# Second expert layer: block transposes, product and gate multiplication on VectorE, and another order of TensorE's sweeps

## What was changed

- VectorE does the two transposes, in blocks of 32 x 32 from SBUF to SBUF, the product of silu(gate) with up (read from PSUM) and the multiplication with the gate vector (read from PSUM). TensorE's transposes and ScalarE's copies behind them are gone, and GpSimd only gathers.
- A partition holds other rows of each weight matrix (8q + 2j + i in place of 256j + 2p + i), to fit the block transposes; it still reads 8 KB in a piece.
- ScalarE copies weight groups 0, 1, 6 and 7 and VectorE the other eight, in bursts at fixed places between units; each expert has at least two units.
- TensorE's loop goes gate of u+1, down of u, up of u+1.

```diff
@@ TensorE
-                with pe.Fori(2, rest) as u:
-                    up(place(u + 1))
-                    turn_x(u + 2)
-                    later = place(u + 2)
-                    down(u, place(u))
-                    turn_g(u + 1)
-                    gate(u + 2, later)
+                with pe.Fori(1, final) as u:
+                    later = place(u + 1)
+                    gate(u + 1, later)
+                    down(u, place(u))
+                    up(u + 1, later)
...
+                def gate(u, e4):
+                    pe.wait_ge(un["xT"], u + 1)
+                    pe.wait_ge(un["hid"], u)
+                    sweep(0, e4, 0, uxT, un["gu"])
+                def up(u, e4):
+                    pe.wait_ge(un["pr"], u)
+                    sweep(1, e4, 4, uxT, un["gu"])
+                def down(u, e4):
+                    pe.wait_ge(un["gT"], u + 1)
+                    pe.wait_ge(un["ye"], u + 1)
+                    sweep(6, e4, 8, ugT, un["w2"])
@@ ScalarE
+                    with act.Fori(before + 1, last + 1) as u:
+                        unit(u)                       # store of the unit before last, silu
+                    weights(e + 1, last, (0, 1, 6, 7))
@@ VectorE
+                def turned_x(u):
+                    v.wait_ge(un["gu"], u * 8)        # the up sweep of unit u-1 is done
...
+                        v.wait_ge(un["x"], u * 16 + 16)
+                    turned(uxT, ux).then_inc(un["xT"], 1)
+                def product(u):
+                    v.wait_ge(un["hid"], u + 1)
+                    v.wait_ge(un["gu"], u * 8 + 8)
...
+                    v.tensor_tensor(ugg, us0, ps[:, 1, 0:256], ALU.mult).then_inc(un["pr"], 1)
+                def turned_g(u):
+                    v.wait_ge(un["pr"], u + 1)
+                    v.wait_ge(un["w2"], u * 4 + 4)
+                    turned(ugT, ugg).then_inc(un["gT"], 1)
+                def gated_before(u):
+                    v.wait_ge(un["w2"], u * 4 + 4)
...
+                    v.tensor_tensor(uyy[:, bass.ds(((u + 1) & 1) * 256, 256)], ps[:, 6, 0:256], ugate, ALU.mult).then_inc(un["ye"], 1)
+                def first_half(u):
+                    turned_x(u + 1)
+                    product(u)
+                def second_half(u):
+                    turned_g(u)
+                    gated_before(u)
...
+                with v.Fori(1, NX - 1) as e:
+                    before, last = last_of(e - 1), last_of(e)
+                    first_half(before + 1)
+                    down_weights(e, before)
+                    middle(before + 1, last)          # loop: second_half(u), first_half(u + 1)
+                    up_weights(e + 1, last, (2, 3))
+                    second_half(last)
+                    up_weights(e + 1, last, (4, 5))
```

More of the change, by code:

```diff
@@ L61 @@
 NSLOT = NX * CAP
-UMAX = 2 * S_LAT // UT + NX
+UMAX = 2 * S_LAT // UT + 2 * NX
 Y_ST = 4 * 16
-U_E, U_BEF, U_N, U_ORD = 0, 48, 64, 66
+U_E, U_LAST, U_ORD = 0, UMAX, UMAX + NX
 U_IX0 = 16
@@ L234, in program @@
         moe["w"] = [sem(f"m0_w{i}") for i in range(PAIRS // 2)]
-        un = {s: sem(f"un_{s}") for s in "gu w2 copied xg turn actsT hid g ye yst0 yst1 h".split()}
+        un = {s: sem(f"un_{s}") for s in "gu w2 act_copied dve_copied x xT hid pr gT ye yst h".split()}
         un["ix"] = rc_in
         un["gate"], GATE = abw[1], 64 + 16 * 4
-        un["gated"], GATED = abp[1], 16
         un["hot"], un["picked"], un["rows"] = mk_rdy, lg_rdy, sc_rdy
@@ L253, in program @@
         zl_in = sems("zl_in0 zl_in1")
+        un["tab"], TAB = st_rdy, 2 + 1
+        un["turn"], TURN = fq_mm, FOLDS + 1 + KE
         sS, dg, eE, aA, tT, aT, pV, lV, lX, hV, yT_mm, yT_ev = sems("sS dg eE aA tT aT pV lV lX hV yT_mm yT_ev")
+        un["yf"], YF = dg, 2 * 16
         hT = at(0, KD, S)
@@ L543, in unit_weights @@
                     if place is not None:
-                        sp.wait_ge(un["copied"], place * PAIRS + (g + 1 - PAIRS))
-                    rows = (w1, w3, w2)[g // 4][1].rearrange("e (j p i) n -> p (e j) (i n)", p=P, i=2)
-                    src = rows[:, bass.ds(e * (KD // 2) + g % 4, 1), :]
+                        sp.wait_ge(un[COPIER[g]], place * 4 + (COPY[g] - 4))
+                    rows = (w1, w3, w2)[g // 4][1].rearrange("e (q j i) n -> q e j (i n)", q=P, i=2)
+                    src = rows[:, bass.ds(e, 1), g % 4, :]
                     sp.dma_start(un_raw[g].rearrange("p k n -> p (k n)").unsqueeze(1), src).then_inc(un["w"][g // 2], 16)
@@ L722, in _ @@
             units()
-            sp.wait_ge(un["copied"], (NX - 1) * PAIRS + 3)
+            sp.wait_ge(un["act_copied"], (NX - 1) * 4 + 2)
+            sp.wait_ge(un["dve_copied"], (NX - 1) * 4 + 1)
             sp.wait_ge(u_st[1], stored(10, 1))
@@ L841, in product @@
[L841 to L870, removed]
+                final = pool.value_load(utab[0:1, U_LAST + NX - 1:U_LAST + NX], min_val=2 * NX - 1, max_val=UMAX - 2)
+                lower = pool.value_load(utab[0:1, U_LAST + NX - 2:U_LAST + NX - 1], min_val=1, max_val=UMAX - 2)
@@ L871, in unit, with gather_x @@
+                pool.wait_ge(un["tab"], TAB)
+                def gather_x(u):
+                    pool.wait_ge(un["xT"], u)
                     pool.sem_inc(un["h"], 1)
-                    at_ = uixf[:, u + 2:u + 3] if isinstance(u, int) else uixf[:, bass.ds(u + 2, 1)]
+                    at_ = uixf[:, u:u + 1] if isinstance(u, int) else uixf[:, bass.ds(u, 1)]
                     pool.tensor_copy(uix[:, 0:1], at_).then_inc(un["ix"], 1)
-                    pool.wait_ge(un["ix"], u + (U_IX0 + 2))
+                    pool.wait_ge(un["ix"], u + (U_IX0 - 1))
@@ L875, in unit @@
                     pool.sem_inc(un["h"], 1)
[L876 to L884, removed]
+                    pool.indirect_dma_start(ux, None, h_rows, bass.IndirectOffsetOnAxis(ap=uix[:, 0:1], axis=0)).then_inc(un["x"], 16)
@@ L885, in units @@
+                gather_x(2)
+                with pool.Fori(3, final + 2) as u:
+                    gather_x(u)
+                pool.wait_ge(un["dve_copied"], (NX - 1) * 4 + 2)
                 pool.wait_ge(sl_rdy, table_set(1) + 1)
-                pool.wait_ge(un["yst0"], ((last_e + 1) >> 1) * Y_ST + Y_ST)
-                pool.wait_ge(un["yst1"], (last_e >> 1) * Y_ST + Y_ST)
+                pool.wait_ge(un["yst"], lower * Y_ST + 3 * Y_ST)
                 pool.sem_inc(un["h"], 1)
@@ L891, in units @@
                                             bass.IndirectOffsetOnAxis(ap=u_slots[:, 1, t - CT:t - CT + 1], axis=0)).then_inc(LOWER[i][0], 16)
-                pool.wait_ge(un["yst0"], (nu >> 1) * Y_ST + 2 * Y_ST)
-                pool.wait_ge(un["yst1"], (nu >> 1) * Y_ST + Y_ST)
+                pool.wait_ge(un["yst"], final * Y_ST + 3 * Y_ST)
                 pool.sem_inc(un["h"], 1)
@@ L922, in gather @@
                 else:
-                    pool.wait_ge(un["copied"], NX * PAIRS)
+                    pool.wait_ge(un["dve_copied"], NX * 4)
                 for i, (t, j) in enumerate(tiles_of(n)):
@@ L1143, in picked_t @@
                         o = i * P + 32 * c
-                        ins = mm(ps[:, 7, o:o + UT], pairs(hall[:, t, :])[:, c, i, :],
+                        ins = mm(ps[:, 7, o:o + UT], eights(hall[:, t, :])[:, c, i, :],
                                  hot0[:, t - CT, :], t == CT and i + c == 0, t == NT - 1 and i + c == 4)
@@ L1204, in units, with sweep @@
             def units():
[L1206 to L1215, removed]
+                pe.sem_inc(un["w2"], 4)
+                def sweep(bank, e4, g0, actsT, s):
                     for g in range(4):
-                        pe.wait_ge(un["copied"], e12 + (g0 + g + 1))
+                        if g0 + g in COPY_WAITS:
+                            pe.wait_ge(un[COPIER[g0 + g]], e4 + COPY[g0 + g])
                         for i in range(2):
@@ L1222, in sweep @@
                         ins.then_inc(s, 1)
[L1224 to L1230, removed]
                 def raw_sweep(bank, g0, actsT, s):
@@ L1240, in raw_sweep, with place @@
                         ins.then_inc(s, 1)
[L1242 to L1259, removed]
+                def place(u):
+                    return pe.value_load(utab[0:1, bass.ds(U_E + u, 1)], min_val=0, max_val=4 * (NX - 1))
+                def gate(u, e4):
[9 more added lines that the diff above has]
+                    sweep(6, e4, 8, ugT, un["w2"])
                 pe.wait_ge(un["hot"], HOT + 1)
                 picked_t(NT - 1).then_inc(un["turn"], 1)
-                pe.wait_ge(un["actsT"], 1)
+                pe.wait_ge(un["xT"], 1)
                 raw_sweep(0, 0, uxT, un["gu"])
                 raw_sweep(1, 4, uxT, un["gu"])
[L1266 to L1271, removed]
                 pe.wait_ge(un["hot"], HOT + 2)
@@ L1276, in units @@
                 ins.then_inc(un["picked"], 1)
-                pe.wait_ge(un["rows"], ROWS_ + 1)
-                turn(4, ux).then_inc(un["turn"], 1)
+                mods(39)
```

(233 more changed lines are left out.)

23 lines of the change are left out of this document (3 added, 20 removed).

## The program it belongs to

```python
def expert_block(args):
    xb, e = args
    return (jax.nn.silu(xb @ w1[e]) * (xb @ w3[e])) @ w2[e]      # 1024 x 1024 each, float32
...
out = lax.map(expert_block, (buf.reshape(nb, MOE_BLOCK, D), block_e)).reshape(P, D)
return jnp.zeros((N, D), h.dtype).at[tok_s].add(out[dest] * w_s[:, None].astype(h.dtype))
...
x_lat = x_lat + mod_lat[5] * y.reshape(B, S, D)
return rmsnorm(x_lat, g_final)
```

## The kernel as it stood

| what | value |
|---|---|
| time, median of 3 runs | 2468.27 us (2462.3 to 2468.44) |
| the profiled execution: span | 2466.4 us |
| TensorE busy over the span | 2322.3 us (94%) |
| VectorE, ScalarE, GpSimd busy | 1626.5, 946.6, 434.0 us |
| units of the second layer | 40 (40 gathers of x) |
| the stage | 1938 us (second unit's gate) to 2432 us |
| 2100 to 2300 us: TensorE busy, DMA | 97%, 411 to 420 GB/s |
| 2300 to 2466 us: TensorE busy, DMA | 129 of 166 us, 381 GB/s |
| granted TensorE clock | 0.86 in 1900 to 2000 us, 1.00 in 2000 to 2300 us |

### Its profile

One profiled execution on the slowest core, in us unless ns is written; L12 is line 12 of the kernel. 1 busy time (PEld: TensorE's weight loads), 2 busy tenths in 40 slices (PEclk: granted clock), 3 DMA queues, 4 the chain that ended last, 5 costly groups with the idle time before them and its releaser, 6 DMA issues.

```text
span 2466.4 us, 42712 instructions
## 1 busy us (share of the span) xinstructions
PE 2322.3 (94%) x16387; PEld 1553.6 (63%) x16388; DVE 1626.5 (66%) x2005; ACT 946.6 (38%) x1167; POOL 434.0 (18%) x461
## 2 busy tenths in 40 slices
PE   6999989999999999999969999999999899999985
PEld 2555534557788888888847887666645455555542
DVE  2899985447888888888875661677534633454544
ACT  3000013115777777777754232466421111111111
POOL 0633432220000000000020000211000223233323
PEclk9999989999999999999989999999998899999997
DMA  9111085539999999999992133212543989999997
GB/s 341 57 48 55 34 303 162 175 127 408 422 422 388 392 393 380 386 386 396 344 345 81 68 124 103 87 55 74 192 154 144 386 321 375 406 421 420 420 420 312
DMA packets 154320, 649.12 MB, mean 263 GB/s; under 512 B 27866, under 2 KB 42874, under 8 KB 99458
## 3 DMA queue, kind: packets, MB, share of 16 engines
q1 hardware_dynamic: 126912, 578.45, 59.8%
q0 software_dynamic: 16192, 57.53, 6.4%
q10 hardware_dynamic: 11138, 12.07, 1.4%
HBM read 595.13 MB, written 52.86 MB: 263 GB/s over the span
## 4 chain that ended last, share of the span: by engine, by line
PE 80%; DMA 9%; DVE 4%; issue 3%; ACT 2%; POOL 1%; SPq 1%; DVEq 0%; ACTq 0%; POOLq 0%
PE ps L970 77%; DMA arena<-in_w_dram 4%; DMA arena<-in_w_in_ab_dram 1%; DVE arena L2377 1%; PE ps L1212 1%; DMA xs_d<-arena 1%; ACT arena L1616 1%; PE ps L1190 1%; PE ps L1196 1%; DMA wx<-in_w_dram 1%; DMA arena<-h_d,uix 1%; PE ps L1059 0%; DMA buf_d<-arena 0%; POOL arena L769 0%; SPq L447 0%
## 5 line engine op out<-in xcount | busy, mean ns | idle before, releaser
L970 PE MATMUL ps<-arena 128*32 128x256 f32 (+5 forms) x10296 | 1191.1, 408 | 38.6 <-ACT arena L1616 11.0
L970 PEld LDWEIGHTS ps<-arena 128*32 128x32 f32 (+1 forms) x10296 | 652.9, 129 | 523.6 <-issue 315.4
L2430 DVE TENSOR_TENSOR wl<-wx,wh 128x2048 fp32r<-128x2048 f32 x228 | 511.6, 2286 | 24.1 <-ACT wh L1616 24.1
L1616 ACT ACTIVATE arena<-ps 128x256 f32<-128x256 f32 (+5 forms) x389 | 176.3, 478 | 865.6 <-PE ps L970 624.8
L1616 ACT ACTIVATE wh<-wx 128x2048 fp32r<-128x2048 f32 x228 | 432.6, 1915 | 84.0 <-PE ps L970 73.7
L2377 DVE COPY arena<-arena 128x2048 f32<-128x2048 f32 x180 | 223.1, 1300 | 272.5 <-PE ps L970 227.4
L970 PE MATMUL ps<-wh,xT 128*128 128x512 f32 x1184 | 380.4, 395 | 5.5 <-DVE xT L2436 3.3
L970 PEld LDWEIGHTS ps<-wh,xT 128*128 128x128 f32 x1184 | 223.2, 188 | 58.1 <-DVE xT L2436 3.7
L2499 DVE SCALAR_TENSOR_TENSOR arena<-arena,par 128x768 f32<-128x768 f32 x232 | 241.1, 1114 | 0.0
L970 PE MATMUL ps<-wl,xT 128*128 128x512 f32 x608 | 240.2, 395 | 0.0
L970 PE MATMUL ps<-wh,gT 128*128 128x512 f32 x608 | 199.4, 399 | 0.0
(11 more groups left out here) (362 smaller groups left out, 2269.8 us busy)
## 6 DMA issues: line engine op xcount, KB each, us to landing
wx<-in_w_dram SPq DMA_DIRECT2D x228, 1024.0 KB, 8.6
arena<-in_w_dram SPq DMA_DIRECT2D x192, 1024.0 KB
arena<-in_w_ada_dram SPq DMA_DIRECT2D x40, 1024.0 KB, 9.2
craw<-in_w_in_c_dram SPq DMA_DIRECT2D x8, 2048.0 KB, 9.8
buf_d<-arena POOLq DMA_DIRECT2D x1, 14848.0 KB, 57.5
arena<-buf_d POOLq DMA_DIRECT2D x19, 512.0 KB, 10.7
buf_d<-arena POOLq DMA_DIRECT2D x19, 512.0 KB, 7.9
arena<-in_w_in_ab_dram SPq DMA_DIRECT2D x8, 1024.0 KB, 12.7
```

The costliest lines, as they stand in the source:

```text
L970: return pe.matmul(bank_ap, lhsT, rhs, start=first, stop=last)
L1616: return act.activation(out_, in_, f, **kw)
L2430: v.tensor_tensor(wl[:, g], wx[:, g], whs[g % NH].bitcast(F32), ALU.subtract).then_inc(m["low"], 1)
```

## Forecast, written ahead of the run

TensorE was taken to set the pace, with DMA at about 420 GB/s a close second limit. Border losses of 48 us, less 7, 8 and 8 us, made it about 25 us slower: 2493 us, between 2454 and 2520.

## On the chip

The edit cost 2.4% of the run time.

| | before | after |
|---|---|---|
| median | 2468.31 us | 2526.47 us (2520.32 to 2529.52) |
| ratio after to before | | 1.024, 95% interval 1.0226 to 1.0254 |
| span of the profiled execution | 2466.4 us | 2518.6 us |

A forecast was written before the change was run, and what follows sets the result against it.

The forecast's parts named there:

- The path inside a unit: Between up sweep and next gate sweep: VectorE's transpose of x, about 0.35 us, plus 0.4 us handoffs; unit about 11.45 us.
- The borders between experts: At 15 expert borders, TensorE waits 1.0 us for groups 2 and 3 and 2.2 us for w2: 48 us lost.
- the number of units: Over the whole stage: 40 units assumed, each going from 11.63 to about 11.45 us.
- the credits: Taken off the 48 us of border losses: some 8 us of earlier waits and perhaps 8 us at the stage's start.
- waits of before that would vanish: TensorE's waits in the kernel before: some 8 us that longer experts hide.
- a quicker start of the stage: At the start of the stage: shared weight copies save perhaps 8 us.
- The way to the other side: At borders: short handoffs, waits fall into weight waits; about 2450 us. Chance of over 0.3% faster: 0.24.
- transposes off TensorE: In each unit: 1.0 us of TensorE transposes removed, VectorE's transpose and handoffs added; 40 units save 7 us.

## Afterwards

### Why the prediction was wrong

**The main cause.** The change makes the kernel 58 us slower. Two parts of it were measured alone. Copying the four w2 groups of an expert in one burst ahead of the transpose of the product costs about 24 us: with two of the four copies made during the up sweep before, the ratio to the kernel before fell from 1.024 to 1.0141. Giving each expert at least two units (a unit is three sweeps over 32 rows) costs about 21 us: the kernel before with only that took 2484.48 us beside 2463.21. The sum is 45 us; the two were not removed together. What remains was not tested apart, and neither were ScalarE's share of the copies and the other order of the weights' rows; the rows of the two traces account for it, below. Taking the transposes away from TensorE brought almost nothing against this.

**The path inside a unit: right, with one size off.** The forecast was that taking TensorE's transposes away would bring almost nothing, since VectorE's transpose of x comes to stand between the up sweep and the next gate sweep. So it was. The block transpose took 0.64 us instead of the estimated 0.35. The estimate came from the rate of a wide transpose with contiguous access, 0.30 us for 256 columns; this one is narrower, where a fixed part weighs more, and reads with a stride of eight elements. The two were not measured apart. TensorE waits 0.93 us instead of 0.75, and a unit takes 11.50 us beside 11.63 before. Ahead of 41 gate sweeps that is 38 us of waiting for about 40 us of transposes removed.

**The borders between experts: right in sum.** The forecast was 1.0 us of waiting for groups 2 and 3 and 2.2 us for w2 at each of 15 borders, 48 us in all. The trace has 0.57 us and 2.14 us, and an expert of two units takes 26.12 us from border to border in place of twice 11.50: 3.12 us a border, 47 us in all. What the forecast put at nothing is the clock. At 4 of the 15 borders TensorE ran the two sweeps behind the wait in 8.80 us in place of 7.11, 7 us in all, as in this row of the changed kernel, with the granted clock of the stretch behind it:

```profile
2242.23 8.80 PE L939 MATMUL ps<-arena 128*32 128x256 f32 x128 [2.14 <-DVE arena L2296]
```
```profile
2242.30:2246.20 3.90, 3.90 (x44) 2.13 (x48) 0.00 (x0) 0.38 (x1) 0.00 (x0) 0.58 1.01 412
2252.10:2256.00 3.90, 3.90 (x76) 2.39 (x74) 0.99 (x3) 0.32 (x1) 1.11 (x2) 1.00 1.02 426
```

The granted clock in the first stretch is 0.58, mostly the lower of the two levels. The Trainium skill, page "TensorE: Matmul & The Clock Gate", section "Part 1: The HAM clock gate (the "warmup" mystery)", says that hardware watches how busy the array has been and gates its clock between 1.2 and 2.4 GHz; the trace agrees, 0.58 in this stretch behind idle time and 1.00 ten microseconds later. Behind the same idle time the two sweeps took 7.11 us at the other 11 borders (granted clock 1.00 from 2216.2 to 2220 us, behind one of them).

**The step that failed: the number of units.** The prediction multiplied by 40 units on both sides. The change raises every expert to two units, and two experts had one: 41 units became 43. At 11.50 us a unit that is 23 us, and the run of the kernel before with that alone measured 21. It was legible in the diff, in a line that changes one column of the unit counts into all of them. Adding those 21 us to the forecast of 25 already gives 46 of the 58.

**The second step that failed: the credits, and the end of the stage.** From the border costs 16 us were taken back, 8 for waits of before that would vanish and 8 for a quicker start of the stage. The start gave about 3. TensorE waited 9.1 us for the first transpose of the product, because VectorE's queue first waits for the gate vector, which is needed only for the multiplication behind it:

```profile
DVE arena L2271 <- DMA cst<-mods_d: 6.5, 1, 6.5
```

In the kernel before GpSimd waited for that vector, and TensorE did not. Even so the first three and two thirds units took 64.8 us beside 65.0 before, with one border in them already. The other credit was far too small. From 1979.5 to 2431.7 us the kernel before ran 37 units in 452.2 us, 22 us more than 37 times 11.63: waits of 14.9 us, 10.4 of them for copied groups, and sweeps at the lower clock behind some of them. The changed kernel ran 39 units from 1984.3 to 2483.3 us in 499.0 us, and 39 times 11.50, 14 borders and the four slower pairs give 499.0: nothing else is left of such waits. The end of the stage was put at nothing and cost 5 us: the last down sweep waited 4.73 us and took 5.35, beside 0.99 and 3.66 before.

The two profiled executions differ by 52.2 us (the one of the changed kernel was the fastest of its four), and the stage by 51.6. In the terms of the forecast, in us:

| part | forecast | from the rows |
|---|---|---|
| transposes off TensorE, 0.13 us a unit | -7 | -5 |
| 15 borders | 48 | 47 |
| start of the stage | -8 | -3 |
| waits and lower clock of before, gone | -8 | -22 |
| two more units | 0 | 23 |
| lower clock behind 4 borders | 0 | 7 |
| last down sweep | 0 | 5 |
| sum | 25 | 52 |

So the two credits came to 25 us in place of 16, and what was missing from the forecast was 35 us of terms put at nothing, the units above all.

**The way to the other side** was that border waits fall into time in which TensorE would wait for weights. Its waits of before did go, 22 us with the clock; whether because experts grew longer or because the border waits gave the transfers time was not separated. In the kernel before with only the longer experts the waits for copied groups fell from 10.4 to 7.0 us. The changed kernel itself was hardly held back by weights that had not landed: from 1960 to 2500 us VectorE never waited for them and ScalarE 6.0 us. When the w2 wait was shortened by 29 us it gained 24. When in addition the transpose of x was cut to an eighth of its columns, which leaves out part of x, 17 us less of waiting for it gained 9.

### What to carry to other kernels

When a queue is given several jobs in a fixed order, compare the work queued ahead of the result that the busiest engine needs next with the time that engine is covered: here 4.64 us of copies in front of a 0.6 us transpose did not fit behind a 3.66 us sweep, and moving two of the copies by one sweep won back 24 us. Moving the transposes off TensorE was worth only 0.13 us a unit here, because the transposed x has a single buffer that comes free only when the next use is due. Read a diff for changes of counts as well as of order: a minimum raised from one to two cost nearly as much as the worst wait. And account for a stage to the end: in this forecast a credit of 8 us that was worth 22, and 12 us of other terms put at nothing, nearly cancelled each other.

### What the runs showed of the hardware

- A block transpose of 128 x 256 f32 whose input is read with a stride of eight elements took 0.64 us, 2.5 ns a column. Contiguous ones took 1.21 us for 1,024 columns (1.18 ns a column) and 0.21 us for 32 (6.6 ns a column), so a part of the time does not shrink with the columns. A line through these two gives an estimate of 0.44 us for 256 contiguous columns; what the stride alone adds was not measured. The Trainium skill, page "VectorE: DVE Perf Modes", section "The three transpose paths", says that this path turns 32 x 32 blocks only; here the weights' rows are dealt to the partitions in another order to suit it.
- Idle stretches of 0.93 us and then 2.1 to 2.3 us, 3.7 us of work apart, sometimes cost another 1.7 us in clock. With 0.51 and 2.27 us the lower clock followed at 11 of 15 borders, with 0.93 and 2.14 us at 4 of 15; why the one with less idle time in all has more of them stays open.
- DMA ran at 420 GB/s over 100 us and more (2160 to 2360 us in the kernel before), nearly all of it weights in single transfers of 1 MB. The Trainium skill, page "DMA: Bandwidth & Descriptors", section "Where 436 GB/s comes from", puts the ceiling of the ports at 435 GB/s; these stretches, at 420, come close to it. The same section puts the limit of HBM for one core at about 358 GB/s and says that it binds transfers from HBM to SBUF; with one core in use the measured 420 lies above it, and the measurement decides.
